# A hybrid attention and expert block: the order of one weight split, of the last matmul tiles and of the norms by token tile

**Profile.** The page is one execution under the profiler, slowest core; times in us unless marked ns, Lnnn a source line. Parts: engine busy times, 40 slices in busy tenths (PEclk is TensorE's granted clock), DMA queues, the critical chain, the costliest instruction groups (busy, mean ns, idle before and its releaser), DMA issues.

```text
span 1338.2 us, 17477 instructions
## 1 busy us (share of the span) xinstructions
PE 1227.7 (92%) x5900; PEld 592.4 (44%) x5901; DVE 518.5 (39%) x617; ACT 335.1 (25%) x478; POOL 178.5 (13%) x363
## 2 busy tenths in 40 slices
PE   4899988984799999999999999999999999999993
PEld 1685766764243343434343444343433434343331
DVE  3467677547123343222233341223333314233343
ACT  1243333533121231211122221112212212221222
POOL 1323000013021011201011210011111101111000
PEclk9899889985799999999999999999999999999996
DMA  9867355637699999998899999979999999999993
GB/s 364 250 232 288 118 187 230 228 120 288 252 376 423 423 425 426 425 425 341 317 398 401 425 425 424 426 277 398 366 426 426 425 426 425 410 425 424 426 423 138
DMA packets 76261, 470.14 MB, mean 351 GB/s; under 512 B 7968, under 2 KB 8112, under 8 KB 25536
## 3 DMA queue, kind: packets, MB, share of 16 engines
q1 hardware_dynamic: 73408, 460.10, 84.8%
q0 software_dynamic: 2816, 9.55, 2.1%
HBM read 466.99 MB, written 2.62 MB: 351 GB/s over the span
## 4 chain that ended last, share of the span: by engine, by line
PE 82%; DVE 6%; DMA 6%; issue 3%; ACT 2%; SPq 0%; POOL 0%; DVEq 0%; ACTq 0%; POOLq 0%
PE bank L1766 37%; PE bank L1780 19%; PE bank L1518 9%; PE bank L1740 5%; DMA t_ring<-in_w 4%; PE bank L1825 3%; DMA t_ring<-in_w_ada 2%; PE bank L1795 1%; PE bank L1753 1%; DVE a_acc L1088 1%; ACT t_ring_lo L459 1%; PE bank L1808 1%; PE bank L1614 1%; PE bank L1573 1%; PE bank L1648 1%
## 5 line engine op out<-in xcount | busy, mean ns | idle before, releaser
L1766 PE MATMUL bank<-t_ring,a_tok 128*64 128x512 f32 x1216 | 272.8, 597 | 1.4 <-DMA t_ring<-in_w 1.4
L1780 PE MATMUL bank<-t_ring,a_uT 128*64 128x512 f32 x1152 | 260.7, 606 | 13.3 <-issue 11.2
L1766 PE MATMUL bank<-a_more_ring,a_tok 128*64 128x512 f32 x1152 | 259.7, 600 | 0.0
L1389 DVE SCALAR_TENSOR_TENSOR a_ys_lo<-bank,a_share,a_ys_hi 64x512 fp32r<-64x512 f32 x128 | 90.5, 747 | 217.3 <-ACT a_ys_hi L1009 216.3
L1025 ACT ACTIVATE a_lin<-bank 128x512 f32<-128x512 f32 x64 | 38.2, 597 | 517.4 <-PE bank L1766 512.0
L1780 PEld LDWEIGHTS bank<-t_ring,a_uT 128*64 128x64 f32 x1152 | 83.2, 139 | 177.2 <-issue 177.2
L1766 PEld LDWEIGHTS bank<-t_ring,a_tok 128*64 128x64 f32 x1216 | 85.6, 137 | 169.4 <-issue 169.3
L1419 DVE TENSOR_SCALAR a_glu<-bank 128x512 f32<-128x512 f32 x64 | 41.8, 689 | 282.4 <-PE bank L1766 282.4
L1766 PEld LDWEIGHTS bank<-a_more_ring,a_tok 128*64 128x64 f32 x1152 | 79.0, 138 | 152.0 <-issue 151.8
L1009 ACT ACTIVATE a_ys_hi<-bank,a_share 64x512 fp32r<-64x512 f32 x128 | 80.4, 676 | 227.9 <-PE bank L1780 227.1
L1518 PE MATMUL bank<-t_ring_lo,a_hT 128*128 128x512 f32 (+1 forms) x288 | 96.6, 409 | 6.3 <-DVE a_gates L1222 2.7
(11 more groups left out here) (263 smaller groups left out, 1213.5 us busy)
## 6 DMA issues: line engine op xcount, KB each, us to landing
t_ring<-in_w SPq DMA_DIRECT2D x256, 1024.0 KB, 14.1
a_more_ring<-in_w SPq DMA_DIRECT2D x128, 1024.0 KB, 14.9
t_ring<-in_w_ada SPq DMA_DIRECT2D x24, 1024.0 KB, 7.4
t_ring<-in_w_in SPq DMA_DIRECT2D x14, 1024.0 KB, 8.7
t_ring<-in_w_out SPq DMA_DIRECT2D x4, 1024.0 KB, 9.6
a_gates<-in_b_gate POOLq DMA_DIRECT2D x2, 1024.0 KB, 8.9
t_ring<-in_w_na_up SPq DMA_DIRECT2D x2, 1024.0 KB, 6.0
t_ring<-in_w_mla_up SPq DMA_DIRECT2D x2, 1024.0 KB, 7.0
```

The costliest lines, as they stand in the source:

```text
L1389: dve.scalar_tensor_tensor(ys_lo[rows, g, part], ps[4 + g][rows, :], share[rows, g, part:part + 1], ys_hi[rows, g, part].bitcast(F32), ALU ...
L1766: ins = pe.matmul(ps[2 * g + c // 2][h * HALF:(h + 1) * HALF], tok[:, g, k, x], w[:, c * BANK:(c + 1) * BANK], start=False, stop=(k == KD ...
L1780: ins = pe.matmul(ps[4 + g][rows * HALF:(rows + 1) * HALF], uT[:, g, 2 * (blk // 2) + k, blk % 2], w[:, k, part * BANK:(part + 1) * BANK], ...
```

**Timings so far.**

| what | before |
|---|---|
| median of 3 runs | 1342.58 us (1342.15 to 1344.41) |
| profiled execution | 1340.25 us |
| span of its trace | 1338.2 us |
| TensorE busy | 1227.7 us, 92% of the span |
| VectorE, ScalarE, GpSimd busy | 518.5, 335.1, 178.5 us |
| chain that ended last, TensorE's share | 82% |
| chain, the up, w_out and other split products (L1518) | 9% |
| chain, transfers of expert weights | 4% |
| mean moved by DMA | 351 GB/s, over 420 GB/s in most slices of the expert stage |

**Task.**

```python
mod = silu(c) @ w_ada + b_ada                     # six vectors: shift, scale, gate, twice
h = rms_norm(x, g_attn_pre) * (1 + scale_a) + shift_a
proj = h @ w_in                                   # q, k, v, two latents, rope key, gate logits
o_na, o_mla = neighborhood_attention(...), mla_attention(...)
gates = sigmoid(gate_logits + b_gate)
merged = gates[..., :D] * (o_na @ w_na_up) + gates[..., D:] * (o_mla @ w_mla_up)
y = merged @ w_out
x = x + gate_a * rms_norm(y, g_attn_post)
h = rms_norm(x, g_ffn_pre) * (1 + scale_f) + shift_f
y = moe_ffn(h, ...)                               # top 4 of 32 experts, clamped SwiGLU, biased softmax router
x = x + gate_f * rms_norm(y, g_ffn_post)
```

**Patch.**

1. The split of the first up tile (`("up", 0, 0)`, high and low part) is moved from behind the attention rounds into round 14.
2. `split_product` gets `by_bank`: it takes the high and low part of one bank before it goes on to the next. It is used for the last tile of the second up product and the last tile of w_out.
3. The inverse roots after w_out, of x, and at the end are made for one token tile at a time, with one semaphore count for each.
4. The last combination makes the rows of token tile 0, then those of tile 1, each with its own branch for more than 64 rows and its own closing matmul; the last add and the final norm follow by token tile.

```diff
-            def inverse_root(g, src):
-                pool.tensor_scalar(st[:, 92:94], src, EPS, None, ALU.add).then_inc(eps_added, 1)
-                pool.wait_ge(eps_added, g - 1)
-                pool.tensor_tensor(st[:, 56 + 4 * g:58 + 4 * g], st[:, 92:94], minus_half[:], ALU.pow).then_inc(rstd, 1)
-                pool.wait_ge(rstd, g + 1)
...
+            def inverse_root(i, dst, src):
+                pool.tensor_scalar(st[:, 92 + i % 2:93 + i % 2], src, EPS, None, ALU.add).then_inc(eps_added, 1)
+                pool.wait_ge(eps_added, i + 1)
+                pool.tensor_tensor(st[:, dst:dst + 1], st[:, 92 + i % 2:93 + i % 2], minus_half[:, 0:1], ALU.pow).then_inc(rstd, 1)
+                pool.wait_ge(rstd, i + 3)
+
+            for tt in range(TT):
+                pool.wait_ge(ms, 3 + tt)
+                o = 40 + 2 * tt
+                pool.tensor_tensor(st[:, 94 + tt:95 + tt], st[:, o:o + 1], st[:, o + 1:o + 2], ALU.add).then_inc(which_made, 1)
+                pool.wait_ge(which_made, 11 + tt)
+                inverse_root(tt, 64 + tt, st[:, 94 + tt:95 + tt])
+            for tt in range(TT):
+                pool.wait_ge(ms, 5 + tt)
+                inverse_root(2 + tt, 68 + tt, st[:, 44 + tt:45 + tt])
...
@@ ScalarE, round n of attention (VectorE the same with make_lo)
-                if n % 4 == 2 and n < 12:
-                    make_hi(act, "gate", n // 4 + 1, 0)
+                if n % 4 == 2:
+                    make_hi(act, *(("gate", n // 4 + 1, 0) if n < 12 else ("up", 0, 0)))
...
-            make_hi(act, "up", 0, 0)
             make_hi(act, "up", 0, 1)
...
@@ ScalarE, the end
-            act.wait_ge(comb_used, PAIRS)
             act.wait_ge(u_made, NE)
-            squares([(out_acc[:, tt], (glu, lin)[tt][:].rearrange("p g n -> p (g n)"), D) for tt in range(TT)], 4)
+            act.wait_ge(first_rows_added, 1)
+            for tt in range(TT):
+                if tt:
+                    act.wait_ge(comb_used, PAIRS)
+                act.activation((glu, lin)[tt][:].rearrange("p g n -> p (g n)"), out_acc[:, tt], ACT.Square, scale=float(D) ** -0.5,
+                               accum_out=st[:, 48 + tt:49 + tt]).then_inc(ms, 1)
...
@@ VectorE
                 for tt in range(TT):
+                    if g:
+                        dve.wait_ge(rstd, 5 + tt)
                     link(dve.scalar_tensor_tensor(h[:, tt], src[:, tt], root(g, tt), modv[:, MODV[4] if g else MODV[1]], ALU.mult, ALU.mult))
...
-            dve.wait_ge(rstd, 3)
             dve.wait_ge(x_again, 16)
             for tt in range(TT):
+                dve.wait_ge(rstd, 3 + tt)
...
-                add_pair(PAIRS - 1)
+                for tt in range(TT):
+                    dve.wait_ge(last_rows, TT * r + tt + 1)
+                    ins = dve.tensor_tensor(out_acc[:, tt], psum[:, (4 + 2 * tt) * BANK:(6 + 2 * tt) * BANK], out_acc[:, tt], ALU.add)
+                    if not tt:
+                        ins.then_inc(first_rows_added, 1)
+                ins.then_inc(comb_used, 1)
...
-            dve.wait_ge(rstd, 5)
             dve.wait_ge(back_in, 32)
             for tt in range(TT):
+                dve.wait_ge(rstd, 7 + tt)
...
@@ TensorE
-                for which, parts in ((0, (0, 1)), (1, (0,))):
-                    if which:
+                turns = [(which, nb) for which in range(2) for nb in range(len(banks))]
+                if by_bank:
+                    turns.sort(key=lambda turn: (turn[1], turn[0]))
+                lo_awaited = False
+                for which, nb in turns:
+                    if which and not lo_awaited:
                         made_lo(pe, *name)
...
-                        (u == 0, u == 1))
+                        (u == 0, u == 1), by_bank=(br == 1 and u == 1))
...
-                    (u == 0, u == 3))
+                    (u == 0, u == 3), by_bank=(u == 3))
...
+                def last_combination(count):
+                    pe.wait_ge(ys_act, 4 * (r * NE + NE))
+                    pe.wait_ge(ys_dve, 4 * (r * NE + NE))
+                    pe.wait_ge(wT_made, r * PAIRS + PAIRS)
+
+                    def products(g, tt):
+                        for part in range(2):
+                            for i, rows in enumerate((ys_hi, ys_lo)):
+                                pe.matmul(ps[4 + 2 * tt + part][:], wT[:, g, part, tt], rows[:, g, part], start=(g == 0 and i == 0), stop=(i == 1), skip_group_check=True)
+
+                    for tt in range(TT):
+                        products(0, tt)
+                        many(count, lambda: products(1, tt))
+                        pe.matmul(ps[5 + 2 * tt][:, 0:2], zero[:], zero[:, 0:2], start=False, stop=True, skip_group_check=True).then_inc(last_rows, 1)
...
-                combine(PAIRS - 1, NE, flag(pair_i, NE - 1))
+                last_combination(flag(pair_i, NE - 1))
```

More of the change, by code:

```diff
@@ L382, in build @@
         share_made = sem("share_made")
+        last_rows, first_rows_added = sem("last_rows"), sem("first_rows_added")
         places_turned, places_out, order_made, in_order, placed = (
@@ L845, in _ @@
             two_sweeps(pool, sweep)
-            pool.wait_ge(ms, 5)
-            inverse_root(4, st[:, 48:50])
+            for tt in range(TT):
+                pool.wait_ge(ms, 7 + tt)
+                inverse_root(4 + tt, 72 + tt, st[:, 48 + tt:49 + tt])
         @block.scalar
@@ L970, in _ @@
                                          scale=float(D) ** -0.5, accum_out=st[:, 40 + i:41 + i])
-            ins.then_inc(ms, 1)
+                ins.then_inc(ms, 1)
             for tt in range(TT):
                 act.wait_ge(x1_made, tt + 1)
-                ins = act.activation(h[:, tt], xt[:, tt], ACT.Square, scale=float(D) ** -0.5, accum_out=st[:, 44 + tt:45 + tt])
-            ins.then_inc(ms, 1)
+                act.activation(h[:, tt], xt[:, tt], ACT.Square, scale=float(D) ** -0.5, accum_out=st[:, 44 + tt:45 + tt]).then_inc(ms, 1)
             for tt in range(TT):
@@ L1213, in _ @@
                     make_lo(dve, "gate", n // 4, 1)
-                if n % 4 == 2 and n < 12:
-                    make_lo(dve, "gate", n // 4 + 1, 0)
+                if n % 4 == 2:
+                    make_lo(dve, *(("gate", n // 4 + 1, 0) if n < 12 else ("up", 0, 0)))
                 if ada_at(n):
@@ L1237, in _ @@
                 turned(oT, oT_lo, 4 * (a // 2), a % 2, "oT", a)
-            make_lo(dve, "up", 0, 0)
             make_lo(dve, "up", 0, 1)
@@ L1269, in _ @@
                 dve.tensor_tensor(xt[:, tt], xt[:, tt], ysb[:, tt], ALU.add).then_inc(x1_made, 1)
-            dve.wait_ge(rstd, 4)
             drained(dve, "mod", 3, 1)
@@ L1404, in add_pair @@
                 def add_pair(n):
-                    dve.wait_ge(comb_full, r * PAIRS + n + 1)
+                    dve.wait_ge(comb_full, r * (PAIRS - 1) + n + 1)
                     for tt in range(TT):
@@ L1500, in _, with split_product @@
                     drained(pe, "hT", tt, q)
-            def split_product(name, banks, operands, whole, last_use=True):
+            def split_product(name, banks, operands, whole, last_use=True, by_bank=False):
                 arrived(pe, *name)
@@ L1510, in split_product @@
                 made_hi(pe, *name)
-                for which, parts in ((0, (0, 1)), (1, (0,))):
-                    if which:
-                        made_lo(pe, *name)
[L1514 to L1521, removed]
+                turns = [(which, nb) for which in range(2) for nb in range(len(banks))]
[4 more added lines that the diff above has]
+                    if which and not lo_awaited:
+                        made_lo(pe, *name)
+                        lo_awaited = True
+                    for i in range(chunks):
+                        for part in ((0, 1), (0,))[which]:
+                            lhs, rhs = operands(nb, i, part, views[which])
+                            last_product = pe.matmul(banks[nb], lhs, rhs, start=(whole[0] and which == 0 and i == 0 and part == 0),
+                                                     stop=(whole[1] and which == 1 and i == chunks - 1), skip_group_check=True)
+                    if whole[1] and which:
+                        last_product.then_inc(full_f, 1)
                 if not whole[1] and last_use:
```

**Outcome.** Change in run time: -0.49%.

The changed kernel took 1335.70 us (median of 7 runs, 1333.03 to 1338.38) against 1342.15 us for the kernel before on the same chip (7 runs, 1337.32 to 1344.41). The ratio is 0.9951, with a 95% interval of 0.9930 to 0.9971: faster by about 6.5 us, 3.9 to 9.4 us by the interval times 1342.15. The forecast was 1332.1 us, a gain of 10.5 us by the first median, with a range up to 1335.6 us; the measured median lies 0.1 us above that range.

A forecast was written before the change was run, and what follows sets the result against it. At the expert stage's two edges, one chain of small steps was taken to set the time while TensorE waits. Gains of 2.4, 5.2 and 3.7 us summed to 11.3, less 0.8, giving 1332.1 us, range 1328.5 to 1335.6 us.

The forecast's parts named there:

- w_out and the two norms: After w_out: first squares 2.8 us earlier, GpSimd's work on one tile hidden behind VectorE's on the other; 5.2 us won.
- The up split moved into round 14: Round 14: worth nothing, as the first up product waits for transposed attention rows and needs the low part only behind 16 matmuls.
- The second up product, drained bank by bank: Before w_out: draining starts some 2.8 us earlier under the matmuls, ScalarE's split still waits for the last bank; 2.4 us won.
- The end by token tile: After the experts: first half of add, square and root overlaps the second half of the matmuls; some 3.7 us won.
- The added branch: In the last combination, made by token tile: an added branch costs about half a microsecond.
- Time won ahead of the experts: Expert stage: its first product starts when the router is through, so time won before it should move the whole stage.
- the named way to slower: Round-14 wait adds 4.2 us, weight transfers absorb the front's gain, added branch eats the end's: 1346.8 us; slower, chance 0.02.
- the 11.3 us of the sum: Whole kernel: the forecast gains of second up product 2.4, norms 5.2 and end 3.7 us, added up.
- The 0.8 us taken off for extra steps on GpSimd: Whole kernel: 0.8 us subtracted from the summed gain for extra small steps on GpSimd.

**Why the prediction was right in direction and too large in size.**

The main cause of the measured gain (6.5 us of the 10.5 us forecast) is the overlap at the two edges of the expert stage. From the first up matmul to the first gather (the first matmul of the expert stage) the kernel takes 81.81 us instead of 84.98 us (81.80 us in a second trace). Of these 3.2 us, 2.4 us come from the last tile of the second up product, taken bank by bank: with its old order put back they were gone. The other 0.7 us are what w_out and the two norms left. From the last combination to the end the kernel takes 15.35 us instead of 18.26 us, and with the last part of the change alone on the kernel before 15.34 us. Together that is 6.1 us, beside 6.5 us in the times.

The forecast came out too large because two costs were not in it: GpSimd's small steps are held up by VectorE's adds of two SBUF operands (1.5 us ahead of the experts, 0.46 us at the end), and the router product behind the new order ran at the lower clock level, 1.2 instead of 2.4 GHz (1.9 us). Some 1.1 us more went with w_out's clock, which differs from trace to trace.

Step by step:

- *The up split moved into round 14 is worth nothing.* Right. From the transposes of that round to the first up matmul it is 18.52 us in both traces (225.32 to 243.84, 227.26 to 245.78). VectorE did wait for ScalarE there (1.00 us) and then made its part (2.29 us), but the first up matmul came no later for it.
- *The second up product, drained bank by bank, gives 2.4 us.* Right, and by the way forecast: VectorE starts draining 19.02 instead of 21.84 us behind the first up matmul, ScalarE's split of the w_out tile still waits for the last bank, and w_out starts at 28.57 instead of 31.01 us, or at 31.07 us with the up product's old order put back.
- *w_out and the two norms, 5.2 us: the squares start 2.8 us earlier, and GpSimd's work on one token tile hides behind VectorE's on the other.* Too large, and this is the step that failed. From the first w_out matmul to the first gather it is 53.24 us instead of 53.97 us, 0.7 us less. The overlap does not hold where VectorE adds two operands from SBUF: GpSimd's step then did not end before VectorE's, and took 1.14 us where it takes 0.19 us undisturbed, and 1.19 us instead of 0.22 us. VectorE in turn waited 1.05 and 0.77 us. With the adds reading one operand from PSUM these steps took 0.19 and 0.22 us, and the stretch from the first square of y to the gather was 1.5 us shorter.
- *The granted clock was left out of the same step.* From the start of the second token tile's transposes, ahead of the router, to VectorE's work on that tile's logits it took 8.68 us instead of 6.78 us, 1.9 us more: the router product ran at 1.2 GHz for its 6.87 us, where before the clock rose to 2.4 GHz and it took 3.95 us. Ahead of it TensorE now stands idle for 1.34 us between the transposes of the two tiles, instead of 0.49 us; the length of this gap alone does not decide it, since with the adds reading from PSUM it was 0.69 us and the product took 6.88 us. The slow product comes with the changed front: in five traces of kernels that have the moved up split, w_out's last tile by bank and the norms by token tile, and no filling, the product took 6.87 to 6.88 us, in two that have none of them 3.95 and 3.96 us. Which of these parts brings it, no run separates. With TensorE kept busy by 47 spare matmuls, whose results nobody reads, around w_out and the norms the clock stood at 0.99 to 1.00 there, the product took 1.87 and 1.94 us for its two tiles, and the 8.68 us became 6.81 us.
- *w_out itself*, in the same step, came from its first matmul to the first square in 20.84 us instead of 22.53 us, 1.7 us and not 2.8 us earlier, because 12 instead of 6 of its matmuls ran at the lower level (0.43 us from one start to the next instead of 0.23 us). As far as the runs show this was not the change's doing: with the same order and the same idle gap ahead of it, it took 20.83 us in a second trace of the changed kernel and 18.40 us, with no slow matmul, in the kernel whose norms, behind w_out, add from PSUM.
- *The end by token tile, 3.7 us.* Near: 2.9 us. GpSimd's last step took 1.52 us beside VectorE's add of two SBUF operands instead of 0.57 us, and 0.46 us of that shows as VectorE's idle time. The added branch, put at about half a microsecond, took 0.64 us with its closing matmul (1.07 us between two starts that otherwise follow at 0.43 us).
- *Time won ahead of the experts moves the whole stage.* Right: it takes 991.12 us before and 990.86 us after from the first gather to the last combination, so the weight transfers did not absorb the gain, as the named way to slower had it.

So of the 11.3 us of the sum, 1.1 (w_out's clock), 1.9 (the router's clock), 1.5 (GpSimd held up in the norms) and 0.46 us (the same at the end) are accounted for as lost, 5.0 us, which leaves 6.3 us against the 6.1 us of the traces; the small rest lies at the end. The 0.8 us taken off for extra steps on GpSimd was for the wrong thing: not the number of steps but what runs beside them counts. That it moved the forecast the right way was luck.

It could have been read before. In the trace of the kernel before, GpSimd's copy of one column took 0.61 us, and 1.92 us when VectorE subtracted two SBUF operands beside it:

```profile
312.07 0.61 POOL L810 COPY a_pick<-a_which_e 128x1 f32<-128x1 f32 x1
...
314.41 2.02 DVE L1277 TENSOR_TENSOR a_xs_lo<-a_h,a_xs_hi 128x1024 fp32r<-128x1024 f32 x1
314.51 1.92 POOL L810 COPY a_pick<-a_which_e 128x1 f32<-128x1 f32 x1
```

Both began within 0.1 us of one another and ended at the same time, 316.43 us. The Trainium skill, "SBUF — State Buffer", section "Who interferes with whom", states that a VectorE instruction with two SBUF inputs contends with a GpSimd instruction that reads SBUF, and that the port pair the two share is an exclusive lock. The traces here agree, with 1.14 us against 0.19 us.

What stays open is how the time divides between front and end. With the end put back as it was, over both token tiles, the changed kernel took 1335.0 us, level with the whole change (1335.7 and 1333.75 us), though its trace shows the end 2.2 us longer; with the end by token tile alone the kernel before took 1340.35 against 1342.11 us. The expert stage alone differs by up to 5.5 us between the traces of the eight runs (985.66 to 991.14 us), which is more than either part is worth, so medians of 4 to 12 runs do not divide them; the distances within a trace do. The granted clock differs with it: the five traces at 990.84 to 991.14 us spend 35 to 42 us of the stage at the lower level, the three shorter ones (988.94, 987.97 and 985.66 us) 30.6, 32.2 and 24.0 us. What sets it there is not shown.

**What to carry to other kernels.**

Before work is moved to GpSimd to hide behind VectorE, look at what VectorE runs there: here, instructions of 1.2 to 2.0 us with two SBUF operands made one-column steps 0.95 to 1.3 us longer, and adds with one operand in PSUM did not. When a stage is cut into tiles so that its engines overlap, look at TensorE's granted clock behind the cut: here the router product went from 3.95 to 6.87 us and took back 1.9 us of the gain. Compare distances between landmarks of one trace when the effect is 3 us in 1340.

**What the runs showed of the hardware that was not expected.**

The router product, 16 matmuls of 128x32 as 32 instructions, kept TensorE busy for 7.00 of 7.00 us and still ran at a granted clock of 0.50 throughout; behind spare matmuls of 512 columns the same product ran at 0.99. The busy share in a profile is therefore to be read with the granted clock beside it.

Filling TensorE's idle stretches in the changed kernel with matmuls that nobody reads made it faster still: 1327.8 us (4 runs, 1324.18 to 1330.72) against 1343.25 us for the kernel before in the same rounds, 15.5 us by the medians, 12.1 to 19.9 us by the interval. Against the changed kernel's trace, its own is 3.95 us shorter ahead of the first gather, 2.44 us of that in w_out, which one unfilled trace also won, and 5.2 us shorter in the expert stage, which the filling does not touch. That stage is one trace, and why its clock stood lower for less time is open.
